# Delta rule: the blocks of L and of the inverse move to SyncE's queue, the first outputs load sooner, the loop over the sets is written out

## The chip, the cores and the metric

The kernel runs on one core of a Trainium2 chip. The metric is the device time of one execution in microseconds, smaller is better. PE is TensorE, DVE VectorE, ACT ScalarE, POOL GpSimd and SP SyncE; DMAs are issued here from SP's and POOL's queues (and a few small ones at the start from ACT's).

## The reference

Two layers over 256 tokens of width 2048, all in float32. Layer 0 is attention and a convolution module with a shared projection; layer 1 is a gated DeltaNet of 32 value heads. Each is followed by a SwiGLU FFN. The change touches only layer 1. Its core, per head and chunk of 64 tokens:

```python
lower = jnp.where(strict, jnp.einsum("nbhid,nbhjd->nbhij", kb, kc) * decay, 0.0)
a_mat = lower + jnp.eye(CHUNK, dtype=jnp.float32)
sol = lax.linalg.triangular_solve(a_mat, rhs, left_side=True, lower=True, unit_diagonal=True)
...
intra = jnp.einsum("bhid,bhjd->bhij", qi, ki) * di
v_new = ui - jnp.einsum("bhck,bhkv->bhcv", wi, state)
...
o = rms_norm(o, o_norm) * jax.nn.silu(zf)
return o.reshape(bsz, seq, GDN_V_WIDTH).astype(h.dtype) @ w_out
```

The kernel forms L for tiles of 128 tokens, two tiles a head, and inverts it.

## The kernel before

**Groups and quarters.** Every projection is a stream of groups: a group is 512 output columns, its weights come in four quarters of 1 MB (512 rows each) into raw[0..3], one DMA each from SP (L413). ACT makes the upper part w_hi of a quarter in two halves (L562), DVE the rest w_lo (L959), and PE multiplies with both (L1811 with w_hi, L1804 with w_lo). w_hi and w_lo have two buffers, so quarter c + 1 is split while PE works on c. A quarter's raw buffer is free when its w_lo is made, so SP may load a quarter one whole group ahead: load of group G, quarter c, waits for the w_lo of group G - 1, quarter c. After a group ACT copies the second half of the accumulator into tmp (L569) and DVE adds the first (L965), four times; PE needs those sums before it overwrites that part of the accumulator.

**Sets.** Layer 1 works on its heads in four sets of 8 value heads. Set j has six groups: 0 and 1 are its gate z, 2 to 5 are q, k, v of set j + 1. In the last set (segment in1_last) groups 2 to 5 are the first half of the output projection, whose input are the outputs of sets 0 and 1. The delta rule of set j is woven between the instructions of these groups: generators gdn_pe, gdn_act, gdn_dve and gdn_pool give out a few instructions at each tick, in an order written by hand through the clock numbers of upto(clock, n). POOL ticks 24 times a group and is held by nothing but its waits.

**The loop.** walk() gives segment in1 (sets 0 to 2) as one pass written out and a loop of two passes on PE, ACT, DVE and POOL, and as a loop of three on SP. A segment with unrolled=True is written out on all of them.

**Way of L.** DVE finishes L of a pair of heads at L1457 (D_L in gd_dve[a]). POOL then stores the 32 x 32 diagonal blocks into l_diag in DRAM by 8 DMAs (L1658), waits for them (ld_out), and loads them, one block a partition, into Lb by 2 DMAs (L1662). DVE waits for ld_in at the head of invert(), and solves in small steps (L1545 first, L1622 last), a few at each tick, from the end of group 1 on. POOL then stores the solved blocks to x_diag (3 DMAs, L1667) and loads them into XT (4 DMAs, L1674); DVE transposes XT into X (L1486).

**Way of the masks.** At the start of a set POOL saves the outputs of the last one (L1683), waits for the save, loads rows into L and I (L1635), and applies affine_select (L1645). ACT waits for O_LMASK before its exponentials of L (L896).

**Outputs.** In in1_last, group 2, POOL loads the outputs of set 0 over qk_in (L538, once PE is done with q and k: P_KQ), ACT and DVE split them into xs (og_upper at L602, og_lower at L1034, two pieces each), then those of set 1 follow (L543, when og_ready is 2). PE waits for og_ready c + 1 at quarter c.

Of the kernel before, what the change touches and what calls it, by code (L numbers as in the profile page):

```python
# [15 lines left out]
TT = T // P  # L16
# [4 lines left out]
NCH = 4  # L21
# [10 lines left out]
SETS = 4  # L32
# [64 lines left out]
def plan():  # L97
# [14 lines left out]
    def z(j):  # L112
        return [Group("in1", 8192 + 1024 * j, "x", "gdn_z0", step=1024),
                Group("in1", 8192 + 1024 * j + GW, "x", "gdn_z1", step=1024)]

    def qkv(j):
# [11 lines left out]
    segs += [Segment("in1_first", 1, qkv(0)),  # L128
             Segment("in1", SETS - 1, z(0) + qkv(1), deltanet=True),
             Segment("in1_last", 1, z(SETS - 1) + [Group("out1", GW * n, "x", "resid", at=n) for n in range(4)],  # L130
# [20 lines left out]
def trunk(nc, x, norm_mix0, w_in0, fgate_bias0, conv_w0, conv_b0, conv_ln_g0, conv_ln_b0, w_out0,  # L151
# [14 lines left out]
    with ctx:  # L166
# [233 lines left out]
        def sync_program(sp_e):  # L400

            sp_e.dma_start(stage[:], x.rearrange("o (t p) d -> p (o t) d", p=P)).then_inc(x_in, 16)

            def load(here, before, kc):
                g, G = here.g, here.G
                w = weights[g.w]
                for c in range(NCH):
                    if not is_first(G):

                        sp_e.wait_ge(lo_ready, 8 * G + 2 * c - 6)  # L410
                    r0 = g.row + c * g.kc * P
                    col = bass.ds(g.col + g.step * here.i, GW)
                    sp_e.dma_start(raw[:, c, 0:g.kc], w[r0:r0 + g.kc * P, col].rearrange("(k p) n -> p k n", p=P))\  # L413
                        .then_inc(raw_in[c], 16)
# [8 lines left out]
        def pool_program(pool):  # L423
# [83 lines left out]
            def visit(here, before, kc):  # L507
# [24 lines left out]
                if s.deltanet:  # L532
                    if b == 0:
                        steps[0] = gdn_pool(pool, set_of(here))
                    if s.name == "in1_last" and b == 2:

                        all_heads(pool, gd_pe, NP * (SETS - 1) + P_KQ)
                        pool.dma_start(qk_in[:].rearrange("p a b t -> p (a b) t"), og_rows(0)).then_inc(og_back, 16)  # L538
                    for c in range(NCH):
# [10 lines left out]
        def scalar_program(act):  # L550
# [89 lines left out]
            def visit(here, before, kc):  # L640
# [8 lines left out]
                if s.name == "in1_last" and b == 2:  # L649
                    act.wait_ge(og_back, 16)  # L650
                    act.wait_ge(acc_ready, 4 * G)
                    og_upper(0, 2, qk_old)
                if s.name == "out1b" and here.starts:
# [3 lines left out]
                for c in range(NCH):  # L657
# [11 lines left out]
                    if c == 3 and before is not None and before.g.kind.startswith("gdn"):  # L669
                        silu_act(act, before)  # L670
                    if s.name == "in1_last" and b == 2 and c == 1:
                        act.wait_ge(og_back, 32)
                        og_upper(2, 2, qk_old)
                    if s.name == "in1_last" and b == 5 and c in (1, 2):
# [277 lines left out]
        def vector_program(dve):  # L952
# [135 lines left out]
            def visit(here, before, kc):  # L1088
# [8 lines left out]
                if s.name == "in1_last" and b == 2:  # L1097
                    og_lower(0, 2, qk_old)
                if s.name == "out1b" and here.starts:
                    og_lower(6, 2, zs)  # L1100
                taps = before is not None and before.b in before.s.conv_of
                for c in range(NCH):
# [11 lines left out]
                    if c < NCH - 1 or not on:  # L1114
                        split(1)
                    if s.name == "in1_last" and b == 2 and c == 1:
                        og_lower(2, 2, qk_old)
# [509 lines left out]
        def gdn_pool(pool, j):  # L1627
            clock = [0]
# [22 lines left out]
            pool.memset(XTb[:].rearrange("p (i s) -> p i s", s=33)[:, :, 0:1], 1.0).then_inc(gd_pool, 1)  # L1651
            all_heads(pool, gd_dve, ND * j + D_L)
            apart(pool)
            for r in range(4):
                part = slice(32 * r, 32 * r + 32)
                for t in range(TT):
                    dst = l_diag[16 * r:16 * r + 16].rearrange("(h t) (i c) -> i h t c", t=TT, c=32)[:, :, t]
                    pool.dma_start(dst, L[part, :, 2 * t, part]).then_inc(ld_out, 16)  # L1658
            pool.wait_ge(ld_out, 128 * j + 128)
            apart(pool)  # L1660
            for half in range(2):
                pool.dma_start(Lb[64 * half:64 * half + 64, 0:1024], l_diag).then_inc(ld_in, 16)  # L1662
            yield from upto(clock, 60)
            pool.wait_ge(inv_dve, N_INV * j + N_SOLVE)
            apart(pool)
            for q, (part, c0, c1) in enumerate(((0, 0, 256), (64, 256, 512), (0, 512, 1024))):
                pool.dma_start(x_diag[:, c0:c1], XTb[part:part + 64, c0:c1]).then_inc(xd_out, 16)  # L1667
            pool.memset(X[:], 0.0).then_inc(gd_pool, 1)
            pool.wait_ge(xd_out, 48 * j + 48)
            pool.wait_ge(gd_pool, NO * j + NO)  # L1670
            apart(pool)
            for r in range(4):
                part = slice(32 * r, 32 * r + 32)
                pool.dma_start(XT[part].rearrange("p h t c -> p (h t) c")[:, :, part],  # L1674
                               x_diag[16 * r:16 * r + 16].rearrange("q (i c) -> i q c", c=32)).then_inc(xd_in, 16)
            last = isinstance(j, int) and j == SETS - 1
            if last:
                pool.dma_start(og_old[:], og_rows(SETS - 2)).then_inc(og_old_in, 16)
            yield from upto(clock, 144)
# [482 lines left out]
```

## Time and profile before

| | |
|---|---|
| runs | 2882.95 us median of 3 (2877.07 to 2883.55) |
| profiled execution | 2876.12 us, its span 2874.6 us |
| busy | PE 2761.7 (96%), DVE 1888.9 (66%), ACT 1399.3 (49%), POOL 544.1 (19%) |
| mean granted clock of PE | 0.98 |
| from the queues | SP 473.99 MB, POOL 24.75 MB |

The four delta-rule sets lie from about 1262 to 2026 us of the span; before and after them run the other segments, which the change leaves alone. A row of a timeline has start and length in us, engine, line, operation, what is written from what, a count, and in brackets the engine's idle time before it and what released it. In the windows, PEclk is the granted TensorE clock: 1.0 is 2.4 GHz, 0.5 is 1.2 GHz. SPq is the queue that SP issues to.

### The profile page before, as it was taken

What the parts mean: (1) busy time and instruction counts of PE and PEld (TensorE: products, weight loads), DVE (VectorE), ACT (ScalarE), POOL (GpSimd) and SP (SyncE); (2) the same over time, 40 slices, a digit from 0 to 9 for tenths busy, and PEclk for the clock granted to TensorE, in tenths of its full rate; (3) what the DMA queues carried; (4) which work ended last, traced back from release to release, by engine and by line L of the source; (5) the groups of instructions that cost most, each with busy time, mean ns of one, the idle gap of its engine ahead of it and who ended that gap; (6) DMA issues with size and microseconds to landing.
All of it is one profiled execution on the core that took longest, in us unless ns stands there. A gap on an engine that the chain in (4) does not pass through costs nothing. (4 is left out here: it accounts for less than half of the span.)

```text
span 2874.6 us, 43741 instructions
## 1 busy us (share of the span) xinstructions
PE 2761.7 (96%) x15925; PEld 2420.5 (84%) x15925; DVE 1888.9 (66%) x2476; ACT 1399.3 (49%) x2136; POOL 544.1 (19%) x508
## 2 busy tenths in 40 slices
PE   5999999999999999999999999989999999999997
PEld 5888788888888888887978878879888888888886
DVE  4699675655655557678679577775765555555555
ACT  3477544444444444464473563744454444444443
POOL 4001140211211215111020010120332112101114
PEclk8999999999999999999999999999999999999999
DMA  5454355556555555465355454563455555555553
GB/s 181 156 167 162 110 193 195 185 182 193 188 189 191 190 176 189 148 209 167 121 202 158 155 162 142 188 195 132 171 195 190 186 187 186 190 188 190 190 172 106
DMA packets 245816, 501.20 MB, mean 174 GB/s; under 512 B 10904, under 2 KB 11513, under 8 KB 244121
## 3 DMA queue, kind: packets, MB, share of 16 engines
q1 hardware_dynamic: 237232, 473.99, 50.2%
q0 software_dynamic: 5616, 24.75, 2.5%
q8 instruction: 96, 1.57, 0.2%
q10 hardware_dynamic: 2808, 0.38, 0.1%
q14 instruction: 64, 0.52, 0.1%
HBM read 491.64 MB, written 7.44 MB: 174 GB/s over the span
## 5 line engine op out<-in xcount | busy, mean ns | idle before, releaser
L959 DVE TENSOR_TENSOR w_lo<-raw,w_hi 128x1024 fp32r<-128x1024 f32 (+1 forms) x912 | 1149.8, 1296 | 724.9 <-ACT w_hi L562 723.6
L562 ACT ACTIVATE w_hi<-raw 128x1024 fp32r<-128x1024 f32 (+1 forms) x912 | 907.0, 1037 | 937.4 <-PE acc L1804 921.2
L1811 PE MATMUL acc<-xs,w_hi 128*128 128x512 f32 x5120 | 1293.2, 399 | 56.4 <-ACT w_hi L562 23.2
L1811 PEld LDWEIGHTS acc<-xs,w_hi 128*128 128x128 f32 x5120 | 941.7, 191 | 243.9 <-issue 31.4
L1804 PEld LDWEIGHTS acc<-xs,w_lo 128*128 128x128 f32 x5120 | 666.4, 191 | 36.3 <-DVE w_lo L959 5.8
L1804 PE MATMUL acc<-xs,w_lo 128*128 128x256 f32 x5120 | 689.9, 284 | 4.1 <-DVE w_lo L959 4.1
L1811 PE MATMUL acc<-hs,w_hi 128*128 128x512 f32 x1920 | 466.2, 391 | 3.9 <-ACT w_hi L562 3.9
L1811 PEld LDWEIGHTS acc<-hs,w_hi 128*128 128x128 f32 x1920 | 350.3, 188 | 71.0 <-ACT w_hi L562 4.7
L569 ACT ACTIVATE tmp<-acc 128x256 f32<-128x256 f32 x448 | 169.1, 382 | 281.3 <-PE acc L1804 217.8
L1804 PEld LDWEIGHTS acc<-hs,w_lo 128*128 128x128 f32 x1920 | 251.4, 191 | 12.5
L1804 PE MATMUL acc<-hs,w_lo 128*128 128x256 f32 x1920 | 255.3, 282 | 0.0
L494 POOL TENSOR_TENSOR ut<-gt,ut 128x1024 f32<-128x1024 f32 x22 | 52.9, 2405 | 837.7 <-DVE ut L1026 837.7
L965 DVE TENSOR_TENSOR ut<-acc,tmp 128x256 f32<-128x256 f32 x336 | 134.0, 420 | 104.6 <-ACT tmp L569 101.4
L472 POOL TENSOR_TENSOR xT<-xT,ut 128x256 f32 (+1 forms) x140 | 105.6, 776 | 507.8 <-DVE ut L965 507.8
L1053 DVE SCALAR_TENSOR_TENSOR gt<-ut,short_w,gt 128x255 f32<-128x255 f32 (+2 forms) x192 | 83.5, 498 | 0.2
L483 POOL TENSOR_TENSOR sq_acc<-sq_acc,sq_one 128x256 f32<-128x256 f32 x60 | 69.1, 1152 | 4.7
L502 POOL TENSOR_TENSOR hs<-ut,hs 128x1024 f32 (+1 forms) x22 | 68.3, 3104 | 5.3 <-POOL hs L499 5.3
L481 POOL TENSOR_TENSOR sq_one<-xT 128x256 f32 (+1 forms) x60 | 63.1, 1052 | 8.4 <-POOL sq_acc L483 4.6
L965 DVE TENSOR_TENSOR gt<-acc,tmp 128x256 f32<-128x256 f32 x96 | 38.3, 420 | 33.1 <-ACT tmp L569 31.8
L1026 DVE TENSOR_TENSOR ut<-ut,rstd 128x1024 f32<-128x1024 f32 x48 | 58.5, 1218 | 0.0
L1683 POOL DMA_DIRECT2D og_save<-zs x3 | 2.7, 913 | 259.8 <-DVE zs L1524 259.8
L1334 ACT ACTIVATE prod<-u_pad,conv_w 128x256 f32<-128x256 f32 x120 | 49.8, 497 | 2.1 <-DVE conv L1346 1.2
(288 smaller groups left out, 1641.6 us busy)
## 6 DMA issues: line engine op xcount, KB each, us to landing
raw<-in_w_in SPq DMA_DIRECT2D x136, 1024.0 KB, 5.2
raw<-in_w_gate SPq DMA_DIRECT2D x88, 1024.0 KB, 5.2
raw<-in_w_up SPq DMA_DIRECT2D x88, 1024.0 KB, 5.2
raw<-in_w_down SPq DMA_DIRECT2D x64, 1024.0 KB, 5.1
raw<-in_w_out SPq DMA_DIRECT2D x48, 1024.0 KB, 5.2
raw<-in_w_down SPq DMA_DIRECT2D x32, 768.0 KB, 4.5
L<-g_rows POOLq DMA_DIRECT2D x4, 1536.0 KB, 7.2
I<-g_rows POOLq DMA_DIRECT2D x4, 1536.0 KB, 11.6
```

Source lines behind the costliest of these rows:

```text
L472: nc.gpsimd.tensor_tensor(row, row, ut[:, m], ALU.add).then_inc(resid_added, 1)
L481: nc.gpsimd.tensor_tensor(sq_one[:], row, row, ALU.mult).then_inc(sq_made, 1)
L483: nc.gpsimd.tensor_tensor(sq_acc[:], sq_acc[:], sq_one[:], ALU.add).then_inc(sq_added, 1)
L502: nc.gpsimd.tensor_tensor(hb[:, bass.ds(4 * i, 4), 1, :], ut[:], hi.bitcast(F32), ALU.subtract).then_inc(h_ready, 1)
L562: nc.scalar.activation(w_hi[:, c % 2, k], raw[:, c, k], ACT.Copy).then_inc(hi_ready, 2 if kc == 1 else 1)
L569: nc.scalar.activation(tmp[:, m % 2], acc[:, m, T:2 * T], ACT.Copy).then_inc(tmp_ready, 1)
L959: nc.vector.tensor_tensor(w_lo[:, c % 2, k], raw[:, c, k], w_hi[:, c % 2, k].bitcast(F32), ALU.subtract).then_inc(lo_ready, 2 if kc == 1 e ...
L965: nc.vector.tensor_tensor(dst, acc[:, m, 0:T], tmp[:, m % 2], ALU.add).then_inc(acc_free, 1)
L1026: nc.vector.tensor_tensor(dst, dst, rstd[:].unsqueeze(1).to_broadcast([P, 4, T]), ALU.mult)\
L1053: last = nc.vector.scalar_tensor_tensor(gt[:, m, s:T], ut[:, m, 0:T - s], w, gt[:, m, s:T], ALU.mult, ALU.add)
L1804: last = mm(acc[:, m, T:2 * T], w_lo[:, c % 2, k, cols], r[:, kk, 0], start=False, stop=end, skip_group_check=True)
L1811: mm(acc[:, m, :], w_hi[:, c % 2, k, cols], r[:, kk], start=kk == 0, stop=end, skip_group_check=True)
```

## The change

- Segment in1 is written out on every engine.
- The DMAs of L (8 and 2) go from gdn_pool to SP, in l_blocks(), called before the load of group 2, quarter 0, of each set, with their waits.
- The DMAs of the inverse (3 and 4) go to SP, in x_blocks(), before the load of group 4, quarter 0.
- In the last set POOL loads the outputs of set 0 from gdn_pool at clock 31 (in group 1). ACT and DVE split the first piece in the last quarter of group 1, and the second at the head of group 2 as before. The wait for acc_ready at 4 G stands now before the pieces of set 1.

```diff
--- before.py
+++ after.py
@@ -126,7 +126,7 @@
     segs += ffn(0, 1)
 
     segs += [Segment("in1_first", 1, qkv(0)),
-             Segment("in1", SETS - 1, z(0) + qkv(1), deltanet=True),
+             Segment("in1", SETS - 1, z(0) + qkv(1), deltanet=True, unrolled=True),
              Segment("in1_last", 1, z(SETS - 1) + [Group("out1", GW * n, "x", "resid", at=n) for n in range(4)],
                      deltanet=True),
              Segment("out1b", 4, [Group("out1", 0, "h0", "resid", row=2048, step=GW, norm=3)])]
@@ -401,10 +401,38 @@
 
             sp_e.dma_start(stage[:], x.rearrange("o (t p) d -> p (o t) d", p=P)).then_inc(x_in, 16)
 
+            def l_blocks(j):
+
+                all_heads(sp_e, gd_dve, ND * j + D_L)
+                for r in range(4):
+                    part = slice(32 * r, 32 * r + 32)
+                    for t in range(TT):
+                        dst = l_diag[16 * r:16 * r + 16].rearrange("(h t) (i c) -> i h t c", t=TT, c=32)[:, :, t]
+                        sp_e.dma_start(dst, L[part, :, 2 * t, part]).then_inc(ld_out, 16)
+                sp_e.wait_ge(ld_out, 128 * j + 128)
+                sp_e.wait_ge(gd_pool, NO * j + O_XINIT)
+                for half in range(2):
+                    sp_e.dma_start(Lb[64 * half:64 * half + 64, 0:1024], l_diag).then_inc(ld_in, 16)
+
+            def x_blocks(j):
+
+                sp_e.wait_ge(inv_dve, N_INV * j + N_SOLVE)
+                for part, c0, c1 in ((0, 0, 256), (64, 256, 512), (0, 512, 1024)):
+                    sp_e.dma_start(x_diag[:, c0:c1], XTb[part:part + 64, c0:c1]).then_inc(xd_out, 16)
+                sp_e.wait_ge(xd_out, 48 * j + 48)
+                for r in range(4):
+                    part = slice(32 * r, 32 * r + 32)
+                    sp_e.dma_start(XT[part].rearrange("p h t c -> p (h t) c")[:, :, part],
+                                   x_diag[16 * r:16 * r + 16].rearrange("q (i c) -> i q c", c=32)).then_inc(xd_in, 16)
+
             def load(here, before, kc):
                 g, G = here.g, here.G
                 w = weights[g.w]
                 for c in range(NCH):
+                    if here.s.deltanet and (here.b, c) == (2, 0):
+                        l_blocks(set_of(here))
+                    if here.s.deltanet and (here.b, c) == (4, 0):
+                        x_blocks(set_of(here))
                     if not is_first(G):
 
                         sp_e.wait_ge(lo_ready, 8 * G + 2 * c - 6)
@@ -532,10 +560,6 @@
                 if s.deltanet:
                     if b == 0:
                         steps[0] = gdn_pool(pool, set_of(here))
-                    if s.name == "in1_last" and b == 2:
-
-                        all_heads(pool, gd_pe, NP * (SETS - 1) + P_KQ)
-                        pool.dma_start(qk_in[:].rearrange("p a b t -> p (a b) t"), og_rows(0)).then_inc(og_back, 16)
                     for c in range(NCH):
                         tick(steps, 6)
                         if s.name == "in1_last" and b == 2 and c == 0:
@@ -647,9 +671,7 @@
                     steps[0] = gdn_act(act, set_of(here))
                 qk_old = qk_in[:].rearrange("p a b t -> p (a b) t")
                 if s.name == "in1_last" and b == 2:
-                    act.wait_ge(og_back, 16)
-                    act.wait_ge(acc_ready, 4 * G)
-                    og_upper(0, 2, qk_old)
+                    og_upper(1, 1, qk_old)
                 if s.name == "out1b" and here.starts:
                     all_heads(act, gd_dve, ND * SETS)
                     all_heads(act, gd_pe, NP * SETS)
@@ -668,8 +690,13 @@
                         split(1)
                     if c == 3 and before is not None and before.g.kind.startswith("gdn"):
                         silu_act(act, before)
+                    if s.name == "in1_last" and b == 1 and c == NCH - 1:
+                        act.wait_ge(og_back, 16)
+                        act.wait_ge(w_used, 3 * G + 2)
+                        og_upper(0, 1, qk_old)
                     if s.name == "in1_last" and b == 2 and c == 1:
                         act.wait_ge(og_back, 32)
+                        act.wait_ge(acc_ready, 4 * G)
                         og_upper(2, 2, qk_old)
                     if s.name == "in1_last" and b == 5 and c in (1, 2):
                         act.wait_ge(og_old_in, 16)
@@ -1095,7 +1122,7 @@
                     steps[0] = gdn_dve(dve, set_of(here))
                 qk_old = qk_in[:].rearrange("p a b t -> p (a b) t")
                 if s.name == "in1_last" and b == 2:
-                    og_lower(0, 2, qk_old)
+                    og_lower(1, 1, qk_old)
                 if s.name == "out1b" and here.starts:
                     og_lower(6, 2, zs)
                 taps = before is not None and before.b in before.s.conv_of
@@ -1113,6 +1140,8 @@
                     tick(steps, 1 if on and c < NCH - 1 else 0)
                     if c < NCH - 1 or not on:
                         split(1)
+                    if s.name == "in1_last" and b == 1 and c == NCH - 1:
+                        og_lower(0, 1, qk_old)
                     if s.name == "in1_last" and b == 2 and c == 1:
                         og_lower(2, 2, qk_old)
                     if s.name == "in1_last" and b == 5 and c in (1, 2):
@@ -1649,32 +1678,20 @@
             pool.wait_ge(gd_pool, NO * j + O_XINIT - 1)
             apart(pool)
             pool.memset(XTb[:].rearrange("p (i s) -> p i s", s=33)[:, :, 0:1], 1.0).then_inc(gd_pool, 1)
-            all_heads(pool, gd_dve, ND * j + D_L)
-            apart(pool)
-            for r in range(4):
-                part = slice(32 * r, 32 * r + 32)
-                for t in range(TT):
-                    dst = l_diag[16 * r:16 * r + 16].rearrange("(h t) (i c) -> i h t c", t=TT, c=32)[:, :, t]
-                    pool.dma_start(dst, L[part, :, 2 * t, part]).then_inc(ld_out, 16)
-            pool.wait_ge(ld_out, 128 * j + 128)
-            apart(pool)
-            for half in range(2):
-                pool.dma_start(Lb[64 * half:64 * half + 64, 0:1024], l_diag).then_inc(ld_in, 16)
+            last = isinstance(j, int) and j == SETS - 1
+            if last:
+                yield from upto(clock, 31)
+                all_heads(pool, gd_pe, NP * j + P_KQ)
+                apart(pool)
+                pool.dma_start(qk_in[:].rearrange("p a b t -> p (a b) t"), og_rows(0)).then_inc(og_back, 16)
             yield from upto(clock, 60)
             pool.wait_ge(inv_dve, N_INV * j + N_SOLVE)
             apart(pool)
-            for q, (part, c0, c1) in enumerate(((0, 0, 256), (64, 256, 512), (0, 512, 1024))):
-                pool.dma_start(x_diag[:, c0:c1], XTb[part:part + 64, c0:c1]).then_inc(xd_out, 16)
             pool.memset(X[:], 0.0).then_inc(gd_pool, 1)
-            pool.wait_ge(xd_out, 48 * j + 48)
             pool.wait_ge(gd_pool, NO * j + NO)
-            apart(pool)
-            for r in range(4):
-                part = slice(32 * r, 32 * r + 32)
-                pool.dma_start(XT[part].rearrange("p h t c -> p (h t) c")[:, :, part],
-                               x_diag[16 * r:16 * r + 16].rearrange("q (i c) -> i q c", c=32)).then_inc(xd_in, 16)
-            last = isinstance(j, int) and j == SETS - 1
             if last:
+                pool.wait_ge(xd_out, 48 * j + 48)
+                apart(pool)
                 pool.dma_start(og_old[:], og_rows(SETS - 2)).then_inc(og_old_in, 16)
             yield from upto(clock, 144)
             all_heads(pool, gd_dve, ND * (j + 1))
```

## Rows read from the trace of the kernel before

**Rows 1.** Waits of the whole span: us in total, times, longest.

```profile
DVE prod L1545 <- DMA Lb<-l_diag: 28.2, 4, 8.2
```

**Rows 2.** Timeline of TensorE, start of group 2 in each set.

```profile
1320.19 1.19 PE L1811 MATMUL acc<-xs,w_hi 128*128 128x512 f32 x4 [3.44 <-DVE ut L965]
...
1508.49 1.71 PE L1811 MATMUL acc<-xs,w_hi 128*128 128x512 f32 x4 [2.10 <-DVE ut L965]
...
1702.22 3.93 PE L1811 MATMUL acc<-xs,w_hi 128*128 128x512 f32 x8 [4.51 <-DVE ut L965]
...
1897.10 3.33 PE L1811 MATMUL acc<-xs,w_hi 128*128 128x512 f32 x7 [8.59 <-DVE xs L1034]
```

**Rows 3.** Windows at half clock: stretch, length, PE busy, PEclk, DMA share, GB/s.

```profile
1320.70:1327.50 6.80, 6.04 (x15) 0.54 0.47 154
1477.70:1481.10 3.40, 3.08 (x9) 0.58 0.15 22
...
1641.50:1648.30 6.80, 5.48 (x13) 0.54 0.49 152
1699.60:1706.40 6.80, 3.99 (x9) 0.54 0.19 45
...
1890.70:1900.90 10.20, 3.80 (x9) 0.53 0.39 114
```

**Rows 4.** Timeline, set 1, the masks of L: ScalarE, then TensorE.

```profile
1469.75 0.40 ACT L896 ACTIVATE L<-L,gate_c 128x128 f32<-128x128 f32 x1 [4.56 <-POOL L L1645]
...
1478.02 1.91 PE L1811 MATMUL acc<-xs,w_hi 128*128 128x512 f32 x4 [3.65 <-ACT w_hi L562]
```

**Rows 5.** Timeline around the jump from set 1 to set 2.

```profile
1639.91 1.06 ACT L562 ACTIVATE w_hi<-raw 128x1024 fp32r<-128x1024 f32 x1 [5.45 <-issue]
...
1642.82 3.78 PE L1945 MATMUL aux<-qk_sq,ones 128*128 128x512 f32 x4 [3.51 <-ACT qk_sq L878]
```

**Rows 6.** Timeline of set 0: L, its DMAs, the weights of group 2.

```profile
1289.98 0.37 SPq L413 DMA_DIRECT2D raw<-in_w_in  x1
...
1298.93 0.48 DVE L1457 SCALAR_TENSOR_TENSOR L<-aux,gate_b,L 128x256 f32<-128x256 f32 x1
...
1300.18 4.67 POOL L1658 DMA_DIRECT2D l_diag<-L  x8 [10.40 <-DVE L L1457]
...
1309.16 1.06 POOL L1662 DMA_DIRECT2D Lb<-l_diag  x2 [4.30 <-DMA l_diag<-L]
...
1311.06 1.06 ACT L562 ACTIVATE w_hi<-raw 128x1024 fp32r<-128x1024 f32 x1 [2.51 <-PE acc L1804]
```

**Rows 7.** Line L1658, the stores to l_diag: from issue to landing.

```profile
DMA to landing us min/median/max: 1.8/2.9/5.0
```

**Rows 8.** Line L1662, the loads of Lb: from issue to landing.

```profile
DMA to landing us min/median/max: 3.3/5.9/8.4
```

**Rows 9.** The DMA table: queue, count, KB each, median us to landing.

```profile
raw<-in_w_in SPq DMA_DIRECT2D x136, 1024.0 KB, 5.2
...
raw<-in_w_down SPq DMA_DIRECT2D x32, 768.0 KB, 4.5
...
qk_in<-og_save POOLq DMA_DIRECT2D x2, 1024.0 KB, 7.9
```

**Rows 10.** Timeline, set 0, boundary with the inverse between the sums.

```profile
1351.57 1.19 PE L1811 MATMUL acc<-xs,w_hi 128*128 128x512 f32 x4 [1.08 <-DVE ut L965]
```

**Rows 11.** Timeline of set 3: KQ, the load of outputs, the lower splits.

```profile
1872.29 0.38 PE L2037 MATMUL aux<-qk_in 128*128 128x128 f32 x2
...
1881.61 0.92 POOL L538 DMA_DIRECT2D qk_in<-og_save  x1
...
1895.78 2.35 DVE L1034 TENSOR_TENSOR xs<-qk_in,xs 128x1024 fp32r<-128x1024 f32 x2
```

**Rows 12.** Timeline of set 0: the end of the solve, group 4's first weights.

```profile
1351.76 0.45 DVE L1622 COPY XTb<-rms 64x128 f32<-64x128 f32 x2
...
1368.16 1.07 ACT L562 ACTIVATE w_hi<-raw 128x1024 fp32r<-128x1024 f32 x1 [3.55 <-PE acc L1804]
```

## The prediction

> **What bounds the kernel now.** I read the page first. TensorE is busy nearly the whole span, VectorE and ScalarE well below that (the table above), so only what leaves TensorE idle or slow counts. Over all groups it is fed from w_hi (ScalarE) and w_lo (VectorE), and the raw loads run far ahead. I then took the waits of TensorE in the four delta-rule sets (about 1262 to 2020 us), the timeline of each engine around each wait, and the granted clock of the stretches behind it. Three kinds of loss appear.
>
> First, the wait for Lb. VectorE is stopped until the blocks of L have gone through DRAM, once a set, 28.2 us in all [rows 1]. Its sums of the accumulator stand behind that instruction, and TensorE cannot start group 2 of the set without them: it idles 3.44 us in set 0, 2.10 in set 1, 4.51 in set 2 and 8.59 in set 3 [rows 2]. In set 3 the last name in the wait is xs, since the two og splits come behind the late sums as well. After each of these idles the granted clock is at 1.2 instead of 2.4 GHz for a while [rows 3]. TensorE's work in such a stretch would have needed half its time: 6.04 / 2 = 3.0 us lost in set 0, 3.99 / 2 = 2.0 in set 2, 3.80 / 2 = 1.9 in set 3. For set 1, with a stretch as short as that of 1477.7, I take its 3.08 / 2 = 1.5. So the Lb waits cost 6.4 + 3.6 + 6.5 + 10.5 = 27.0 us. Idles near 1.1 us were not followed by such a fall.
>
> Second, the masks of L. In set 1 ScalarE waits 4.56 us for POOL's select, TensorE 3.65 us behind it [rows 4], and a slow stretch of 1.5 us follows: 5.2 us. Set 3 repeats this, sets 0 and 2 do not.
>
> Third, the jump back between sets 1 and 2. ScalarE's first instruction after it comes 5.45 us late with nothing to wait for ("issue"), and TensorE idles 3.51 us [rows 5], then 5.48 / 2 = 2.7 us of slow work [rows 3]: 6.2 us.
>
> **The loop written out.** Sets 1 and 2 are the only passes through a jump on these engines; sets 0 and 3 stand outside already and show no such issue wait. So I cost straight code at nothing and take away the 6.2 us. But the pause is what hid the mask wait in set 2: the POOL part (save, its landing, two row loads, select) is unchanged, so set 2 will show what sets 1 and 3 do. Put back 5.2. **Net gain 1.0 us**, bounds 0 and 6.2. The Trainium skill (Advanced Engine Details and Errata, Control Flow Timing) puts a compare-and-branch at about 108 ns; by that alone this part would be worth 0.1 us. The trace's 5.45 us speaks against using it for a loop as long as this.
>
> **L's blocks from SP.** Removed from POOL: 8 issues to l_diag, a wait, 2 issues to Lb. On SP they stand ahead of the weights of group 2, quarter 0. In set 0: L is complete at 1298.93 + 0.48 = 1299.4. POOL takes 0.8 us to begin, 4.67 for 8 issues, 4.30 of waiting and 1.06 for the last two, until 1310.2; VectorE gets on at 1317.5. On SP an issue of this kind is not in the trace. The nearest is SP's own weight issue at 0.37 us, the dearest POOL's 4.67 / 8 = 0.58 [rows 6]. I take 0.37, as it is the same engine and queue: 3.0 us. An l_diag store lands 1.8 us after its issue at best, 2.9 in the median, 5.0 at worst [rows 7]. The best stands for an empty queue, and SP has sent nothing since the previous load, where today a weight load runs among the stores. With 1.8 to 2.9 from the last issue at 1302.0 the data are there at 1303.8 to 1304.9, two issues bring 1304.6 to 1305.6, and Lb with 3.3 us lands by about 1309; even with its median 5.9, by 1311.2 [rows 8]. VectorE turns to it near 1317.5 less the quarter of 28.2 [rows 1], 1310.4. So the Lb wait goes, wholly or to 1 us.
>
> What is late next is the **weight load behind it on SP**. Today it is issued at 1289.98, and ScalarE splits it at 1311.06 [rows 6]; that distance was its cover. Now it is issued at 1304.6 to 1305.6, lands 5.2 later if alone, and has 512 KB of Lb before it in the queue: by the 1024 and 768 KB loads (5.2 and 4.5 us) that is 1.4 us [rows 9]. It lands at 1311.2 to 1312.2, 0.1 to 1.1 us late. I take the middle, **0.6 us late**. POOL's prices throughout would put its issue at 1310.2 and its landing at 1316.8: 5.8 us late; that is the far bound. ScalarE's lateness passes to TensorE, since both halves, the SiLU and the four sums are queued behind that split. On top, a boundary where VectorE works between the sums on the inverse shows an idle of 1.08 us [rows 10]; I expect the same here. Left per set: 1.1 + 0.6 = 1.7 us, no slow stretch. Sets 0 to 2: 16.5 - 5.1 = **gain 11.4 us** (bounds 13.2 and a loss, see rivals).
>
> **The first outputs of the last set.** The load of qk_in moves from 1881.61 to where KQ of the last head is done, 1872.29 + 0.38 [rows 11]. With the median of its kind, 7.9 us [rows 9], it lands by 1881, though it now runs beside L's blocks. One upper and one lower split move ahead of group 2, between the sums: 1.06 us, as the w_hi split of that shape [rows 6], and 2.35 / 2 = 1.2 [rows 11]. Their cover is whatever slack ScalarE and VectorE have there, and I count none: 2.2 us. The second set of outputs is still asked for only when POOL sees og_ready 2, and now has several queued weight loads beside it: I put 1.4 us more than today. Left in set 3: 1.7 + 2.2 + 1.4 = 5.3; 10.5 - 5.3 = **gain 5.2 us** (bounds 8 and 0).
>
> **The blocks of the inverse on SP.** They wait for the solve, 1351.76 + 0.45 in set 0 [rows 12], then 3 issues (1.1), a landing like the stores' (2.9) and 4 issues (1.5): the weights of group 4 go out near 1357.7 and land by 1363. ScalarE splits them at 1368.16 [rows 12]: cover 5 us, so the cost is nothing; it would take 5 us more in this chain to cost anything. The later quarters are queued right behind and wanted a quarter of a group apart. XT comes no later than from POOL. On POOL nothing waits for the freed time.
>
> **Sum.** 11.4 + 5.2 + 1.0 = 17.6 us. The rows are of an execution of 2876.1 us (span 2874.6), which lies 0.24% below the median 2882.95; the four known times have a mean of 2879.9, and I subtract from that: 2862 us (2858.5 against the profiled execution, 2865.4 against the median).
>
> **Rivals.**
> (a) SP's queue holds the weights up (slower). If SP pays POOL's prices, group 2's first weights are 5.8 us late in every set: TensorE loses 1.1 + 5.8 and a slow stretch of 3.0 (set 0's), 9.9 a set, 39.6, and 3.6 of og in set 3: 43.2 against 27.0 - 1.0 = 26.0 wins, so 15 us more than now: 2895 us. It speaks for it that SP is in order and that 10 small transfers with a full round trip now stand ahead of a load that had 21 us of cover; against it, that SP's issues are cheaper in their row than POOL's [rows 6] and the stores lose their neighbour. It decides from about 3 us late on: then 1.1 + 3 + 2 to 3 a set eats the gain.
> (b) The issuer matters only for the issue (no change). Keep every landing as it is now and change only the issues: 0.8 + 8 x 0.21 + 2 x 0.16 = 2.8 us sooner. The weights are then 3.0 us late, Lb about 2.8 us earlier than now, and a set loses 1.1 + 3.0 + about 2 = 6.1, with og 28: 27 + 1 - 28 = 0, so about 2880. This is the case in which the change does not do what it says. The Trainium skill (DMA: Bandwidth & Descriptors, Issuing engines are not separate DMA queues) says just this: all issuers share the same 16 engines, and spreading saves only the issue time. The trace neither shows nor excludes it, as the stores never ran without a weight load near them.
> (c) All waits vanish. No lateness, boundary at 0.5, og as good as hidden, and the mask wait of set 2 does not return: 26 to 30 us, 2852.
>
> **How the numbers follow.** Forecast 0.60, (a) 0.07, (b) 0.18 (a few us either way), (c) 0.15. A measurement of this kernel tells about 0.3% (8.6 us) from no change. Faster: forecast, (c), and a little of (b): 0.78. Slower: (a): 0.07. The rest, 0.15, same. The range goes from 2847, (c) against the lower runs, to 2878, the near end of (b); the forecast's own would be 2854 to 2870.
>
> **What would show it.** Right: VectorE's wait for Lb under 1 us; TensorE's start of group 2 with idles of 1 to 2 us and full clock after sets 0 to 2; set 2 with a mask wait like set 1 and no issue wait of ScalarE; SP's first load of group 2 some 6 us after L. Wrong: w_hi of group 2 named as waiting for the raw DMA, a slow stretch in all four sets, or TensorE still waiting on sums behind Lb.

## The result, and the profile after

The changed kernel takes 2875.9 us (median of 12 runs, 2872.4 to 2878.7) against 2880.3 us before (12 runs). The ratio is 0.9982 with an interval of [0.9974, 0.9990]: 4 to 5 us faster, within the 0.3% that I called no change. I had forecast 2862 us and a gain of 17.6 us, so the forecast was too large by a factor of about four, and the nearest time was that of rival (b), "the issuer matters only for the issue" (about 2880).

The profiled execution of the changed kernel takes 2877.9 us, its span 2876.1, against 2876.1 and 2874.6 before. The two spans can't be subtracted, since the part ahead of the delta rule, which is the same code, differs by some 7 us between them: the first matmul of set 0's K K (the keys with themselves, from which L is made) starts at 1282.7 before and at 1289.6 after. I therefore use the distances between these matmuls of successive sets, and from the last to the start of the last transposes of the outputs. The sum is 734.8 us before and 729.0 after.

TensorE's waits in the sets (1262 to 2026 us), changed kernel; us in total, times, longest:

```profile
PE acc L1828 <- DVE ut L992: 15.3, 19, 4.0
PE acc L1828 <- ACT w_hi L586: 15.1, 6, 5.2
PE acc L1828 <- DVE xs L1061: 4.9, 1, 4.9
PE aux L1970 <- DVE qk_in L1476: 4.9, 4, 1.2
```

and the same view of the kernel before:

```profile
PE acc L1811 <- DVE ut L965: 21.3, 22, 4.5
PE acc L1811 <- DVE xs L1034: 9.0, 2, 8.6
PE acc L1811 <- ACT w_hi L562: 7.1, 2, 3.7
PE aux L1953 <- DVE qk_in L1447: 4.8, 4, 1.2
...
PE aux L1945 <- ACT qk_sq L878: 3.5, 1, 3.5
```

What stood behind VectorE's sums (ut) and the first splits (xs) has become less, what stands behind ScalarE's w_hi has doubled. Two things are in the 15.1 us: the mask waits of sets 1 to 3 (5.20, 3.46 and 3.47 us; before there were two, the 7.1 us), and about 3 us behind weights that are late, which is new. With the smaller ones the idle is 49.4 us before and 44.2 after. All engines' waits in the same stretch, changed kernel:

```profile
ACT L L923 <- POOL L L1674: 15.1, 3, 6.2
...
ACT w_hi L586 <- DMA raw<-in_w_in: 13.5, 3, 5.5
...
ACT w_hi L586 <- DMA raw<-in_w_out: 5.8, 1, 5.8
...
DVE prod L1574 <- DMA Lb<-l_diag: 1.7, 1, 1.7
```

VectorE's wait for Lb, 28.2 us in [rows 1], is 1.7, in one set. In its place ScalarE waits once a set for the weights of group 2, quarter 0, which it never did before. Set 0 step by step, in the order of [rows 6]:

```profile
1305.88 0.48 DVE L1486 SCALAR_TENSOR_TENSOR L<-aux,gate_b,L 128x256 f32<-128x256 f32 x1
...
1306.45 3.79 SPq L411 DMA_DIRECT2D l_diag<-L  x8
...
1311.44 1.16 SPq L415 DMA_DIRECT2D Lb<-l_diag  x2
...
1312.65 3.88 SPq L441 DMA_DIRECT2D raw<-in_w_in  x4
...
1316.91 0.15 DVE L1574 TENSOR_TENSOR prod<-XTb,Lb 128x4 f32<-128x4 f32 x1
...
1320.93 1.06 ACT L586 ACTIVATE w_hi<-raw 128x1024 fp32r<-128x1024 f32 x1 [5.46 <-DMA raw<-in_w_in]
...
1325.64 1.35 PE L1828 MATMUL acc<-xs,w_hi 128*128 128x512 f32 x4 [1.95 <-ACT w_hi L586]
```

L is complete at 1306.4; the weights are issued 6.3 us later and are there only 8.3 us after that. ScalarE would have begun when TensorE freed the w_hi buffer; that wait was 2.51 us in [rows 6], so 5.46 - 2.51 = 2.95 us is lateness. TensorE's group 2, the four sets against [rows 2] (3.44, 2.10, 4.51, 8.59 us):

```profile
1515.12 1.20 PE L1828 MATMUL acc<-xs,w_hi 128*128 128x512 f32 x4 [0.88 <-ACT w_hi L586]
...
1706.01 2.11 PE L1828 MATMUL acc<-xs,w_hi 128*128 128x512 f32 x8 [1.08 <-DVE ut L992]
...
1893.46 3.56 PE L1828 MATMUL acc<-xs,w_hi 128*128 128x512 f32 x8 [4.03 <-DVE ut L992]
...
1912.00 6.24 PE L1828 MATMUL acc<-xs,w_hi 128*128 128x512 f32 x16 [4.93 <-DVE xs L1061]
```

The last line is the third quarter of that group in set 3: it waits for the outputs of set 1, 0.42 us before, 4.93 now. And the clock, against [rows 3]; stretch, length, busy, granted clock, DMA share, GB/s:

```profile
1325.90:1332.70 6.80, 6.36 (x16) 0.55 0.54 176
1482.90:1489.70 6.80, 4.78 (x12) 0.55 0.00 0
1670.70:1677.50 6.80, 4.83 (x12) 0.54 0.00 0
1858.40:1865.20 6.80, 5.31 (x14) 0.54 0.00 0
...
1909.60:1916.40 6.80, 4.40 (x10) 0.54 0.48 157
```

The slow stretches in the sets sum to 37.4 us, to 40.8 before: nearly as many. Three follow the mask waits of sets 1 to 3, the first follows an idle of only 1.95 us. One more, not shown, lies at the start of group 2 in set 3 (3.40 us long).

### The profile page after: what moved, and what is told of

Its sections match the earlier page's. It is cut to its first block and busy times, and to the rows that moved or that the text cites. A ratio compares the mean times of both kernels' runs of the same rounds, so it can differ in the third digit from the quotient of the medians.

```text
span 2876.1 us, 42750 instructions
## 1 busy us (share of the span) xinstructions
PE 2768.7 (96%) x15925; PEld 2427.8 (84%) x15925; DVE 1892.2 (66%) x2476; ACT 1398.4 (49%) x2136; POOL 507.7 (18%) x440
```

## The experiments

Two theories for the missing 13 us (17.6 less the 4 to 5 measured). **A**: the change does what it says to the Lb wait, and gives it back through late weights and what follows from them, because L's transfers stand ahead of them on SP. **B**: one of the other parts costs, the written-out loop or the early outputs. Each ratio is against the kernel before, run beside it.

**The loop alone.**

```diff
-             Segment("in1", SETS - 1, z(0) + qkv(1), deltanet=True),
+             Segment("in1", SETS - 1, z(0) + qkv(1), deltanet=True, unrolled=True),
```

> The kernel before with segment in1 written out and nothing else. Theory A (the changed kernel lost its gain to weights of group 2 that land about 3 us late, not to the unrolling): the 5.45 us issue wait of ScalarE at the start of set 2 is gone, set 2 gets the mask wait of sets 1 and 3 (3.5 us idle and a slow stretch), net gain 0 to 2 us. The Lb waits of VectorE stay at 28 us in all. Rival B (straight code costs fetches somewhere): new issue waits on ScalarE or TensorE and 3 us or more slower than before.

Measured: 2877.2 us, ratio 0.9993 [0.9983, 1.0003]. ScalarE has no issue wait left in the sets, and TensorE has the mask wait in set 2 too:

```profile
1483.31 1.88 PE L1811 MATMUL acc<-xs,w_hi 128*128 128x512 f32 x4 [3.46 <-ACT w_hi L562]
...
1671.47 2.08 PE L1811 MATMUL acc<-xs,w_hi 128*128 128x512 f32 x4 [3.46 <-ACT w_hi L562]
```

The 5.45 us pause [rows 5] had hidden it. The part is worth about 2 us, with an interval from 1 us slower to 5 us faster; the sum had 1.0. No new issue wait appears on ScalarE or TensorE, so straight code shows no price here.

**The change without the early outputs.** The edit puts the load of set 0's outputs and their first splits back where group 2 begins.

```diff
             if last:
-                yield from upto(clock, 31)
-                all_heads(pool, gd_pe, NP * j + P_KQ)
-                apart(pool)
-                pool.dma_start(qk_in[:].rearrange("p a b t -> p (a b) t"), og_rows(0)).then_inc(og_back, 16)
...
                 if s.name == "in1_last" and b == 2:
-                    og_upper(1, 1, qk_old)
+                    act.wait_ge(og_back, 16)
+                    act.wait_ge(acc_ready, 4 * G)
+                    og_upper(0, 2, qk_old)
...
```

> The changed kernel with the outputs of set 0 loaded, split and awaited as before. Theory A: the early outputs are worth little in the changed kernel, since its set 3 still idles 4.0 and 4.9 us; without them set 3 idles about 8 to 9 us at its group 2 and under 1 at quarter 2, so this kernel is within 2 us of the changed one. Rival C (the early outputs are what costs: their load runs beside the L stores and the weights): the weights of group 2 in set 3 land 6 to 8 us after their issue instead of 9.8, and this kernel is 3 us or more faster than the changed one.

Measured: 2873.7 us, ratio 0.9980 [0.9970, 0.9989], the same as with them. TensorE idles 7.25 us at group 2 of set 3 and 0.94 at its third quarter; with the early outputs it is 4.03 and 4.93. What the early splits win ahead of the group is waited for in it. ScalarE still waits for the weights (5.1 us in set 3, 3.3 to 4.1 in the others), so the early splits aren't what makes them late.

For the load itself the run says nothing, because it went out as early as before. POOL no longer has the blocks of L to move, runs ahead to the load and is held there only by the last KQ:

```profile
1863.63 0.92 POOL L566 DMA_DIRECT2D qk_in<-og_save  x1 [15.73 <-PE aux L2048]
```

That is 24.7 us after the mark of its set (1838.9); in the changed kernel it is 24.8 (1874.36 against 1849.54). In both the load stands 1.6 to 1.8 us ahead of Lb, and in both the weights of set 3 land latest (9.1 and 9.8 us after their issue, 6.1 to 8.3 in the other sets). What this load adds to the lateness of set 3 is open here; the fourth experiment has a hint.

**L's blocks one load later.**

```diff
-                    if here.s.deltanet and (here.b, c) == (2, 0):
+                    if here.s.deltanet and (here.b, c) == (2, 1):
                         l_blocks(set_of(here))
```

> The changed kernel with the blocks of L called one load later: before group 2, quarter 1, so that quarter 0 goes out at its old place. Theory A: ScalarE no longer waits for a raw load at group 2, quarter 0 (5.5 us of idle there in set 0 now), TensorE's idle at the start of group 2 falls to about 1 us in sets 0 to 2 with no slow stretch in set 0, and the kernel is 4 to 8 us faster than the changed one (2868 to 2872 us). If the late weights are not the cause, no change within 2 us, or quarter 1 becomes late in the same way and takes the wait over.

Measured: 2862.0 us, ratio 0.9939 [0.9925, 0.9952]. One changed number takes the gain from about 5 us to 17.6. That this is the very number of the forecast is chance: here the weights are not late at all, and the early outputs, for which I had counted 5.2 us, bring nothing. ScalarE waits for no raw load in the sets. The waits of TensorE there:

```profile
PE acc L1828 <- DVE ut L992: 14.9, 19, 1.1
PE acc L1828 <- ACT w_hi L586: 7.6, 3, 3.5
PE aux L1970 <- DVE qk_in L1476: 5.8, 4, 2.1
...
PE acc L1828 <- DVE xs L1061: 2.6, 1, 2.6
```

No idle behind a sum is above 1.1 us, as I had forecast for the boundary, and the idle is 36.5 us in all instead of 44.2. The slow stretches sum to 17.0 us instead of 37.4. Theory A is shown: the place of the ten transfers in SP's order is the only thing that changed. It moved the time by more than I had expected (11 to 12 us by the ratios, not 4 to 8), since I had left out the clock. Not all of the 7.7 us less idle in this profile comes from the weights: the mask wait of set 2 fell to 0.65 us in this execution, because VectorE was late in another place (2.1 us at K K), and the wait at the third quarter of set 3 was 2.6 us, while two other kernels with the same place of L have 4.9 there. The run with the inverse on POOL, below, is free of both accidents.

**Quarter 1 held back until quarter 0 has landed.**

```diff
+                    if here.s.deltanet and (here.b, c) == (2, 1):
+                        sp_e.wait_ge(raw_in[0], 16 * G + 16)
```

> The changed kernel in which SP holds the load of group 2, quarter 1, until quarter 0 has landed. It asks why quarter 0, issued 6.3 us after L is complete, landed 8.3 us later and not 6.6. Theory A1 (the quarters issued right behind it share the engines with it): its landing falls to about 5.2 to 6.6 us, ScalarE's waits for a raw load at group 2 shrink by 1 to 2 us a set, and the kernel is 2 to 5 us faster than the changed one, as later quarters have room. Theory A2 (it is only the 512 KB of Lb ahead of it and the late issue): the landing stays at 8 us and quarter 1 becomes late as well, so it is as fast as the changed kernel or slower.

Measured: 2873.8 us, ratio 0.9974 [0.9965, 0.9983], not to be told from the changed kernel (0.9982 and, in a second series, 0.9978). ScalarE still waits 4.60, 3.27 and 3.67 us in sets 0 to 2, and 8.60 in set 3, where it was 5.79:

```profile
1319.68 1.06 ACT L588 ACTIVATE w_hi<-raw 128x1024 fp32r<-128x1024 f32 x1 [4.60 <-DMA raw<-in_w_in]
...
1884.00 1.06 ACT L588 ACTIVATE w_hi<-raw 128x1024 fp32r<-128x1024 f32 x1 [8.60 <-DMA raw<-in_w_out]
```

In set 0 the weights, issued at 1312.2, are there 7.5 us later; in the two profiles of the changed kernel it is 8.3 and 7.4. The means of sets 0 to 2 are 6.9 us here, 7.7 and 7.3 there. So the loads behind account for less than 1 us; most of the lateness is the late issue and what stands ahead. How the rest of the landing divides between Lb and the transfer itself stays open. In set 3 POOL's load of the outputs happened to go out at 1868.5, 6.8 us before Lb and not 1.6, and had landed before Lb was issued at 1875.3. Lb then landed after 3.5 and 4.1 us instead of 6.8 and 8.0, and the weights after 7.5 instead of 9.8. So the outputs' load is likely a part of the lateness in set 3; no run changes it alone.

**The changed kernel once more.**

> The changed kernel once more, for a second profile of it: whether the lateness of group 2's first weights (ScalarE's waits of 5.5, 4.4, 3.7 and 5.8 us for a raw load) and the wait at quarter 2 of set 3 (4.9 us) come again, and how far the lengths of the slow stretches vary. Expected: the same waits within 1.5 us each, slow stretches that differ, time 0.998 of before.

Measured: 2874.9 us, ratio 0.9978 [0.9968, 0.9987]. ScalarE waits 4.57, 5.28, 4.07 and 5.30 us for the raw load (5.46, 4.39, 3.67, 5.79 in the first profile), TensorE 4.91 us at the third quarter. The mask waits are 3.47, 3.48 and 3.46 us: the 5.20 of the first profile was of that execution. The slow stretches in the sets sum to 27.2 us here and 37.4 there.

**L's blocks on POOL, with the early outputs and the written-out loop.** The diff to the first experiment is the change's own part for the outputs, with POOL's load at clock 31 behind its transfers of L.

> The kernel before with the loop written out and the early outputs, while POOL still moves the blocks. Theory A: set 3 waits for the sums behind Lb (VectorE stopped 7 us) whatever the outputs do, and TensorE's idle at group 2 falls from 8.6 only by the splits, to 5 to 7 us; 1 to 4 us faster than the unrolling alone (2873 to 2876 us). It should not be faster than the kernel with the blocks on SP and the later place.

Measured: 2878.3 us, ratio 0.9995 [0.9982, 1.0008]. VectorE waits 28.8 us for Lb, and set 3 shows 6.07 and 4.34 us in the places of 8.96 and 0.34 of the loop alone. I had expected 1 to 4 us over the loop alone (0.9993); it is the same. Again the early outputs move a wait and win nothing.

**The inverse's blocks back on POOL**, with L's blocks one load later.

```diff
-                    if here.s.deltanet and (here.b, c) == (4, 0):
-                        x_blocks(set_of(here))
...
+            for q, (part, c0, c1) in enumerate(((0, 0, 256), (64, 256, 512), (0, 512, 1024))):
+                pool.dma_start(x_diag[:, c0:c1], XTb[part:part + 64, c0:c1]).then_inc(xd_out, 16)
             pool.memset(X[:], 0.0).then_inc(gd_pool, 1)
+            pool.wait_ge(xd_out, 48 * j + 48)
...
```

> The kernel with the blocks of L before quarter 1, and the blocks of the inverse back on POOL's queue. Theory: nothing waits for the inverse's transfers on either queue, as the weights of group 4 had 5 us of cover: the same as that kernel (0.994) within 2 us. Rival: the waits of SP for the solve delay weights, and this one is 3 us or more faster.

Measured: 2864.8 us, ratio 0.9949 [0.9934, 0.9964], against 0.9939 [0.9925, 0.9952] with them on SP: no difference that the two intervals can tell, and not the 3 us or more that POOL would have won if SP's wait for the solve delayed weights. Its profile prices the place of L without the two accidents of the other one: all three mask waits are 3.46 us, the wait at the third quarter is 4.93, and yet TensorE's idle is 39.7 us, against 43.5 in the second profile of the changed kernel, and the slow stretches sum to 13.6 us against 27.2.

**A semaphore each for the rows of L and of I**, on top of L's blocks one load later. This goes after the largest wait that was left.

```diff
-                               g_rows[src:src + 1, bass.ds(n * j, n)].to_broadcast([P, n])).then_inc(rows_in, 16)
+                               g_rows[src:src + 1, bass.ds(n * j, n)].to_broadcast([P, n])).then_inc(rows_in[src], 16)
...
-            pool.wait_ge(rows_in, 32 * j + 32)
...
             for t, fill, sign in ((L, -NEG, 1), (I, NEG, -1)):
+                pool.wait_ge(rows_in[int(sign < 0)], 16 * j + 16)
...
```

> The third kernel of this series with a semaphore each for the row loads of L and of I, so that the select on L starts when L's rows are there (8 us after issue) and not when I's are (12.6). Theory: the mask wait of ScalarE in sets 1 to 3 (3.5 to 6 us) comes from the wait for both loads; it goes, with TensorE's idles of 3.5 to 5.2 us and the slow stretches of 3 us behind them: 12 to 18 us faster than the third kernel (2852 to 2860 us). Rival: ScalarE is late for another reason (the save of the outputs before the loads), and the gain is under 5 us.

Measured: 2846.9 us, ratio 0.9885 [0.9870, 0.9899], the fastest kernel of the study, 15 us below the one it is built on. The idle of TensorE at the end of group 0 is 0.38 us in set 1, and one slow stretch is left in all four sets:

```profile
1480.87 2.12 PE L1827 MATMUL acc<-xs,w_hi 128*128 128x512 f32 x8 [0.38 <-DVE ut L992]
...
1885.24 5.03 PE L1827 MATMUL acc<-xs,w_hi 128*128 128x512 f32 x11 [4.91 <-DVE xs L1061]
```

**The same without the early outputs.** Its diff is that of the second experiment.

> The fastest kernel so far (blocks of L before quarter 1, masks on their own semaphore) with the outputs of set 0 loaded and split as in the kernel before. Theory: with the weights in time the early outputs are worth what they take from the start of group 2 in set 3: here TensorE idles 6 to 7 us there and about 1 at quarter 2, in the fastest kernel 2.5 and 4.9 us; this one is 0 to 4 us slower. If the wait at quarter 2 costs as much as is won, the two are equal.

Measured: 2847.9 us, ratio 0.9882 [0.9864, 0.9900], the same. TensorE idles 5.49 us at the start of group 2 of set 3 in place of 4.91 at its third quarter.

**The separate semaphores on the kernel before, and on the written-out loop.**

> The kernel before (loop kept, L by POOL) with a semaphore each for the row loads of L and of I. Theory: the mask waits of sets 1 and 3 (3.65 and 3.46 us of TensorE's idle and slow stretches of 1.5 us) go; set 2 has none, as the issue wait after the jump, which stays, hides it: 8 to 11 us faster than before (2869 to 2872 us). This also prices the unrolling once no mask wait takes its place: 6 us, not 1. Rival: the select on L is late anyway, and the gain is under 3 us.

Measured: 2874.8 us, ratio 0.9973 [0.9964, 0.9983], 7 to 8 us, just under what I expected. The mask waits go; VectorE's wait for Lb grows to 32.6 us, and the pause at the jump stays:

```profile
1643.43 3.78 PE L1944 MATMUL aux<-qk_sq,ones 128*128 128x512 f32 x4 [3.57 <-ACT qk_sq L878]
...
1702.76 3.92 PE L1810 MATMUL acc<-xs,w_hi 128*128 128x512 f32 x8 [4.64 <-DVE ut L965]
```

> The kernel before with the loop written out and a semaphore each for the row loads of L and I; POOL still moves the blocks of L and of the inverse. Theory: the issue wait after the jump and all mask waits are gone, and the Lb waits stay (VectorE stopped about 30 us in all): 13 to 16 us faster than before (0.994 to 0.996). The distance to the fastest kernel (0.9885) is then what SP's queue with the later place is worth, 16 us or so. If it is as fast as the fastest, the blocks on SP do nothing.

Measured: 2867.7 us, ratio 0.9960 [0.9946, 0.9974]. That is 11.5 us, just under what I expected. By the ratios (0.9973 and 0.9960) writing out the loop is worth 3.7 us once no mask wait takes the pause's place, where I had expected 6; but the intervals overlap, and the 2 us of the loop alone are not to be told from it. From 0.9960 to 0.9882, 22 us (expected 16), is what moving the blocks to SP is worth when neither weights nor masks are in its way.

The length of the four sets by their marks, set 0 to 1, 1 to 2, 2 to 3, and 3 to its last transposes, in us. Behind them stand TensorE's idle in the sets, and what the clock costs: half of TensorE's busy time in the stretches at half clock.

| kernel | 0 | 1 | 2 | 3 | sum | idle | clock |
|---|---|---|---|---|---|---|---|
| before | 184.8 | 196.2 | 186.1 | 167.7 | 734.8 | 49.4 | 15.5 |
| changed | 183.2 | 189.5 | 187.2 | 169.1 | 729.0 | 44.2 | 15.6 |
| changed, second profile | 182.3 | 187.7 | 186.8 | 168.5 | 725.3 | 43.5 | 11.9 |
| L one load later | 180.3 | 185.6 | 183.7 | 164.8 | 714.4 | 36.5 | 8.2 |
| the same, inverse on POOL | 180.3 | 184.7 | 185.2 | 164.5 | 714.7 | 39.7 | 5.4 |
| L later and separate semaphores | 180.3 | 180.9 | 180.5 | 160.0 | 701.6 | 30.0 | 2.4 |

What a row has less in its last two columns than the first accounts for its shorter sum within 1 us. (The windows of [rows 3] and of the result begin some 0.5 us before the clock falls; here they run from fall to rise.)

## Why the prediction was wrong

**The load behind L on SP was mis-sized; this is the step that failed.** I put it 0.6 us late, between 0.1 and 1.1. Measured are 2.95 us in set 0, and by the same subtraction 1.9 (set 1, 4.39 - 2.45), 1.2 (set 2) and 3.3 (set 3). The sign that I had named for this came in all four sets: w_hi of group 2 waits for the raw DMA. Term by term: L's issues cost 0.47 us each, not 0.37, and Lb's 0.56 (1.2 us too little over all ten); the stores landed after 1.6 us in the median, better than the 1.8 to 2.9 I used; so the weights went out 6.3 us after L, a little beyond my 5.2 to 6.2. The landing made the difference: 8.3 us in set 0 where I had 5.2 + 1.4 = 6.6. The 5.2 is the median of all loads of this size. The kernel before already held a nearer number, its own weight load that goes out beside Lb (issued at 1309.35, Lb at 1309.16 and 1309.69):

```profile
raw<-in_w_in SPq DMA_DIRECT2D x1, 1024.0 KB, 7.9
```

In sets 1 to 3 it is 6.9, 8.9 and 7.6 us. With 7.9 my sum would have said 1.4 to 2.4 us late, and the mean of the four measured is 2.3. The experiment that moves L's blocks by one load takes this lateness away and gains 11 to 12 us over the changed kernel.

How the lateness reached TensorE I had wrong too, and there errors cancelled. At the start of group 2 TensorE idles 1.95 us in set 0, 0.88 and 1.08 in set 1 and 1.08 in set 2, 5.0 us where I had 3 x 1.7 = 5.1, and 4.03 in set 3 where I had 1.7 + 2.2 = 3.9. That is luck: more lateness than I counted met less passing on (in set 2 ScalarE is 1.2 us late and TensorE shows nothing of it), and the first splits of set 3 cost less than my 2.2 (with L one load later the idles there are 1.05, 0.60 and 0.59). The missing gain lies in the clock and at the third quarter of set 3.

**"No slow stretch" failed as well, and it is the larger part of the number.** The forecast took away about 8 us of idle and 9.6 us of the clock's cost (8.4 behind the Lb waits, 2.7 less 1.5 at the jump). By the table the change took 5.2 us of idle and nothing of the clock's cost in the first profile, 5.9 and 3.6 in the second. In the sets of the profile of before the shortest idle with a fall behind it was 2.10 us. After the change the clock fell behind 1.95 us in set 0, and it stayed at half for 6.8 us: 6.36 / 2 = 3.2 us. Set 0 gained 1.6 us instead of 4.7. The second profile has 1.05 and 1.07 us there and no slow stretch, but one behind 1.77 us in set 1. In set 3 both profiles have two slow stretches at group 2, where I had none.

**The written-out loop** was right: the issue wait is gone, set 2 shows the mask wait, and alone it brings about 2 us (forecast 1.0), which its interval can't tell from nothing.

**L's way through DRAM** was nearly right: the wait for Lb is 1.7 us, once, where I had at most 1, and the boundary in time costs 1.0 to 1.1 us. Rival (b) named the time but not the reason, and its 3.0 us of lateness, which set 0 shows, rests on landings that stay as they were. They did not: the stores' median landing fell from 2.9 to 1.6 us, as no weight load runs among them on SP's own queue, while the weights behind them took 7.0 to 9.8 us and not 5.2. The loss came from order. (In rival (a) a sign slipped: the loop's 1.0 us adds to the wins, 28.0 and not 26.0, and only so is it 15 us slower.)

**The early outputs** were the second term that missed: set 3 was to gain 5.2 us and grew by 0.8 to 1.4 us, and without them the time is the same. I had counted 1.4 us for the second outputs' wait at the third quarter; it costs 4.9 - 0.4 = 4.5 us, and a slow stretch. Their load is bound to og_ready 2, which came later in the group than before: POOL issued it at 1899.5, 6.0 us after the group's start at 1893.5; before it was 1.3 us (1898.43 against 1897.10).

**The inverse's blocks** cost nothing that shows, as forecast.

**The base.** The mean of the four times known then, 2879.9, is close to the 2880.3 of twelve runs, so the miss is in the sum and not in what it was taken from.

## What to carry to other kernels

When a transfer is moved onto a queue that works in order, price what stands behind it: its cover is the distance between its old issue and its use, and a full round trip of the moved transfers has to fit into it with the landing measured on a busy queue. Look in the profile for a load of that size that already runs beside such transfers, and take its landing. It can be enough to let the next urgent load go first; here one index was worth 11 to 12 us. Price the half clock behind each idle that is left, too. And when one wait goes, look for another that it hid: in the trace the mask wait of set 2 took the place of the pause at the jump. By the ratios the loop alone brought 2 us and the separate semaphores 8, both together 11.5 (no more than their sum, given the intervals), and with the blocks on SP behind the first load 33.

## What the runs showed of the hardware

- Two executions of the same code differ mostly through the granted clock. Outside the sets, in code that no experiment touches, the stretches at half clock between 60 and 2800 us sum to 27.3 us in the profile of before, 44.4 in that of the changed kernel and 47.8 in another, while TensorE's idle from 60 to 1262 us is 15.6 and 16.9 us in the first two. The same idle of 3.46 us was followed by none, by 3.4 us or by 6.8 us of half clock in different executions. A profile's span is therefore good to some 7 us here. Most idles repeat within 0.1 us, but not all: the mask wait of set 1 was 5.20 and 3.47 us in two profiles of one kernel.
- A 1 MB load issued right behind 512 KB on the same queue landed after 7.0 to 8.3 us in sets 0 to 2 of the changed kernel, and after 6.4 to 7.5 with nothing issued behind it; the median of all loads of this size is 5.2.
- A 32 KB store of L's blocks landed after 1.9 to 2.3 us from POOL's queue (the first four of set 0, beside the end of an earlier weight load) and after 3.6 to 4.9 (the last four, in flight together with SP's weight load of 1302.7). From SP's queue, with no load beside them, all eight took 1.5 to 1.7.
- An idle of 1.95 us was enough, in one execution, for TensorE's clock to be at half in the stretch behind it. In its second profile 1.77 us was followed by such a stretch too. So were 1.05 and 0.60 us one behind the other with L one load later (set 3, group 2), and 1.00 and 0.59 us with POOL's blocks, the written-out loop and separate semaphores (set 2), while most idles near 1.1 us were not.
- ScalarE's first instruction behind the jump back came 5.45 us late with nothing to wait for, and 5.7 in the kernel before with separate semaphores; with the loop written out this wait was gone.
- SP's issues of L's strided blocks cost 0.47 us each (3.79 for 8), its issues of whole weight quarters 0.37 (0.51 to 0.59 right behind Lb), POOL's of the same blocks 0.58.
